# Transposes of queries and keys divided between VectorE and TensorE in a one-core decoder layer

**Profiler page.** The page is one execution under the profiler, slowest core; times in us unless marked ns, Lnnn a source line. Parts: engine busy times, 40 slices in busy tenths (PEclk is TensorE's granted clock), DMA queues, the critical chain, the costliest instruction groups (busy, mean ns, idle before and its releaser), DMA issues.

```text
span 1371.0 us, 17278 instructions
## 1 busy us (share of the span) xinstructions
PE 1363.4 (99%) x6591; PEld 1144.5 (83%) x6591; DVE 796.3 (58%) x869; ACT 622.4 (45%) x713; POOL 20.5 (1%) x35
## 2 busy tenths in 40 slices
PE   9999999999999999999999999999999999999999
PEld 7888888888888888888888888888888888888887
DVE  5566555444675756699865656444445656544543
ACT  5545445455444444444544444434334444444342
POOL 1111000000000000000000000000000000000000
PEclk9999999999999999999999999999999999999999
DMA  8555554555655556555665555555555555555552
GB/s 278 186 187 182 184 183 154 171 167 168 240 199 192 184 184 204 185 173 205 197 201 185 184 184 190 203 189 188 199 195 185 184 188 190 193 195 184 197 202 92
DMA packets 132550, 258.74 MB, mean 189 GB/s; under 512 B 6250, under 2 KB 8340, under 8 KB 132244
## 3 DMA queue, kind: packets, MB, share of 16 engines
q1 hardware_dynamic: 130336, 257.97, 56.6%
q10 hardware_dynamic: 2164, 0.09, 0.1%
HBM read 255.94 MB, written 2.10 MB: 188 GB/s over the span
## 4 chain that ended last, share of the span: by engine, by line
PE 95%; DVE 4%; issue 1%; DMA 0%; ACT 0%; SPq 0%; DVEq 0%; ACTq 0%
PE ps L896 22%; PE ps L898 22%; PE ps L897 22%; PE ps L911 17%; PE ps L915 9%; DVE ps L769 2%; DVE w_lo L603 1%; PE ps L927 1%; DMA rows<-in_x_dram 0%; PE ps L947 0%; DVE gate L756 0%; PE ps L995 0%; PE ps L1052 0%; PE ps L1014 0%; PE ps L1015 0%
## 5 line engine op out<-in xcount | busy, mean ns | idle before, releaser
L603 DVE TENSOR_TENSOR w_lo<-raw,w_hi 128x1024 fp32r<-128x1024 f32 x480 | 585.3, 1225 | 530.5 <-ACT w_hi L364 528.9
L364 ACT ACTIVATE w_hi<-raw 128x1024 fp32r<-128x1024 f32 x480 | 507.2, 1061 | 671.8 <-PE ps L898 483.5
L911 PE MATMUL ps<-xT,w_hi 128*128 128x512 f32 x1024 | 319.2, 395 | 0.0
L896 PE MATMUL ps<-w_hi,xT 128*128 128x512 f32 x640 | 255.0, 398 | 1.6 <-DVE w_lo L603 1.5
L898 PE MATMUL ps<-w_hi,xT 128*128 128x512 f32 x640 | 249.6, 390 | 0.0
L897 PE MATMUL ps<-w_lo,xT 128*128 128x512 f32 x640 | 249.3, 389 | 0.0
L915 PEld LDWEIGHTS ps<-xT,w_lo 128*128 128x128 f32 x1024 | 190.0, 188 | 43.9
L915 PE MATMUL ps<-xT,w_lo 128*128 128x256 f32 x1024 | 198.9, 278 | 0.0
L911 PEld LDWEIGHTS ps<-xT,w_hi 128*128 128x128 f32 x1024 | 157.2, 189 | 1.4
L896 PE MATMUL ps<-w_hi,merged 128*128 128x512 f32 x384 | 149.5, 389 | 0.3 <-DVE w_lo L603 0.3
L896 PE MATMUL ps<-w_hi,branch 128*128 128x512 f32 x384 | 149.5, 389 | 0.0
(11 more groups left out here) (175 smaller groups left out, 628.3 us busy)
## 6 DMA issues: line engine op xcount, KB each, us to landing
raw<-in_w_in_dram SPq DMA_DIRECT2D x79, 1024.0 KB, 5.1
raw<-in_w_up_dram SPq DMA_DIRECT2D x64, 1024.0 KB, 5.4
raw<-in_w_down_dram SPq DMA_DIRECT2D x64, 1024.0 KB, 5.0
raw<-in_w_out_dram SPq DMA_DIRECT2D x16, 1024.0 KB, 5.0
raw<-in_w_branch_b_dram SPq DMA_DIRECT2D x8, 1024.0 KB, 5.2
raw<-in_w_branch_a_dram SPq DMA_DIRECT2D x8, 1024.0 KB, 5.0
rows<-in_x_dram SPq DMA_DIRECT2D x8, 256.0 KB, 8.4
rows<-in_x_dram SPq DMA_DIRECT2D x1, 2048.0 KB, 7.8
```

Of the source, the lines that this page charges most:

```text
L364: act.activation(w_hi[:, k % RING, :, :], raw[:, k // 2, KH * (k % 2):KH * (k % 2) + KH, :], ACT.Copy).then_inc(hi_made, 1)
L603: dve.tensor_tensor(w_lo[:, k % RING, :, :], raw[:, k // 2, KH * (k % 2):KH * (k % 2) + KH, :], w_hi[:, k % RING, :, :].bitcast(F32), ALU. ...
L896: pe.matmul(o, hi, w_hi[:, s, i, :], start=first, stop=False)
L911: return pe.matmul(ps[:, q0 + j, :], w_hi[:, s, i, P * j:P * j + P], xT[:, t, :, :].rearrange("p a c -> p (a c)"), start=t == 0, stop=t == ...
```

**Starting point.**

| | before |
|---|---|
| time, median of 3 runs | 1372.6 us (1372.34 to 1373.04) |
| the profiled execution's own time | 1372.74 us |
| its span | 1371.0 us |
| granted TensorE clock | 1.00 |
| TensorE matmul busy | 1363.4 us, 99% |
| VectorE busy | 796.3 us, 58% |
| ScalarE busy | 622.4 us, 45% |
| GpSimd busy | 20.5 us, 1% |
| HBM traffic | 188 GB/s over the span |
| chain that ended last | PE 95%, DVE 4%, issue 1% |

**Reference program.**

```
proj = rms_norm(x, norm_mix) @ w_in                    # 2048 x 10248
qa, ka, va, oa, if_pre, qb, kb, vb, gates = split(proj)
h_a = rms_norm(mlstm_chunkwise(qa, ka, va, ig, lf)) * sigmoid(oa)   # 4 heads, q and k 128 wide, v 256
h_b = moba_attention(rms_norm(qb), rms_norm(kb), vb)                # 8 heads, 128 wide, ALiBi, causal
merged = g_A * (h_a @ W_A) + g_B * (h_b @ W_B)
x = x + merged @ W_out
x = x + relu(rms_norm(x, norm_mlp) @ W_up)**2 @ W_down              # 2048 x 8192, 8192 x 2048
```

**Modification.** Three places.

- The attention branch's queries (i = 0 and 1) are turned by VectorE in the jobs of H = 8i+15 and 8i+16, in two groups of eight instructions; its keys (i = 2 and 3) are still turned by TensorE.
- The recurrent branch's queries and keys, four sets of two heads, are turned by VectorE in the jobs of H = 62+5i and 63+5i. TensorE did it after half step 60+5i.
- The transposes of the merged sets, in two groups of eight at half steps 28 and 29 of a set, are now in groups of 6, 5 and 5 at 28, 29 and 30; `merged_hi` and `merged_lo` move from 30 to 31.

A VectorE instruction turns, within each 32x32 block, 32 partitions by 32 columns; 16 of them make a set, and each covers 256 columns (128 for the recurrent heads).

```diff
 (ScalarE, both places)
-                if H == hn(0) + 30:
+                if H == hn(0) + 31:
                     merged_hi(0)
 (VectorE)
+            def turn_blocks(dst, src, first, last, done=None):
+
+                dst = dst.rearrange("p (t m c) -> p m t c", m=M, c=P)
+                src = src.rearrange("p m (t c) -> p m t c", c=P)
+                for block in range(first, last):
+                    r, q = 32 * (block // 4), 32 * (block % 4)
+                    turned = dve.transpose(dst[q:q + 32, :, :, r:r + 32], src[r:r + 32, :, :, q:q + 32])
+                if done is not None:
+                    turned.then_inc(done, 1)
...
+                    if i < 2 and H == 8 * i + 15:
+                        dve.wait_ge(nat_scaled, i + 1)
+                        if i == 1:
+                            dve.wait_ge(if_dve, 2)
+                        turn_blocks(banks(4 + 2 * i, 6 + 2 * i), nat[i], 0, 8)
+                    if i < 2 and H == 8 * i + 16:
+                        turn_blocks(banks(4 + 2 * i, 6 + 2 * i), nat[i], 8, 16, qk_turned)
+                    if H == 62 + 5 * i:
+                        b = 6 + i // 2
+                        dve.wait_ge(kept[b % 2], b // 2 + 1)
+                        dve.wait_ge(qk_kept, 4 + i)
+                        if i == 0:
+                            dve.wait_ge(if_dve, 6)
+                        turn_blocks(ps[:, 7, :], nat[b % 2][:, :, S * (i % 2):S * (i % 2) + S], 0, 8)
+                    if H == 63 + 5 * i:
+                        b = 6 + i // 2
+                        turn_blocks(ps[:, 7, :], nat[b % 2][:, :, S * (i % 2):S * (i % 2) + S], 8, 16, qk_turned)
...
                 if i == 28:
                     dve.wait_ge(mg_made, n + 1)
-                    turn_quarters(4, gate[:, 0, :, :], (0, 32))
+                    turn_blocks(banks(4, 6), gate[:, 0, :, :], 0, 6)
                 if i == 29:
-                    turn_quarters(4, gate[:, 0, :, :], (64, 96), mg_turned)
+                    turn_blocks(banks(4, 6), gate[:, 0, :, :], 6, 11)
+                if i == 30:
+                    turn_blocks(banks(4, 6), gate[:, 0, :, :], 11, 16, mg_turned)
 (TensorE)
                 for i in range(4):
-                    if p == 8 * i + 12:
+                    if i >= 2 and p == 8 * i + 12:
                         pe.wait_ge(nat_scaled, i + 1)
-                        if i == 1:
-                            pe.wait_ge(if_dve, 2)
...
                         turn_rows(4 + 2 * (i % 2), range(4), nat[i % 2], qk_turned)
-                    if p == 60 + 5 * i:
-                        b = 6 + i // 2
-                        pe.wait_ge(kept[b % 2], b // 2 + 1)
-                        pe.wait_ge(qk_kept, 4 + i)
-                        if i == 0:
-                            pe.wait_ge(if_dve, 6)
-                        turn_rows(7, range(2 * (i % 2), 2 * (i % 2) + 2), nat[b % 2], qk_turned)
```

More of the change, by code:

```diff
@@ L539, in _ @@
                         keep_gate(n, 1)
-                    if i == 30:
+                    if i == 31:
                         merged_hi(n)
@@ L761, in gated_a @@
                                   ALU.add).then_inc(mg_made, 1)
[L763 to L771, removed]
             def turn_merged(n, i):
@@ L825, in _ @@
                         dve.wait_ge(kept[i % 2], 15 + i // 2)
-                        turn_quarters(4 if i < 3 else 0, x2, (0, 32))
+                        turn_blocks(banks(4, 6) if i < 3 else banks(0, 2), x2, 0, 8)
                     if H == 8 * (B_OUT + i) + 13:
-                        turn_quarters(4 if i < 3 else 0, x2, (64, 96), x2_turned)
+                        turn_blocks(banks(4, 6) if i < 3 else banks(0, 2), x2, 8, 16, x2_turned)
                     if H == 8 * (B_OUT + i) + 14:
```

**Forecast.** The prediction took TensorE, busy 99% of the span, to bound the kernel. It summed 1372.6 - 3.5 (transposes) - 2.3 (merged waits) = 1366.8 us, between 1364.5 and 1370.0.

**Outcome.** Change in run time: -0.38%.

The kernel after took 1367.72 us, the median of 6 runs (1366.74 to 1369.10), against 1372.83 us for the kernel before on the same chips (6 runs). The ratio is 0.9962, 95% interval 0.9950 to 0.9975: 5.1 us faster, with an interval of 3.4 to 6.9 us.

A forecast was written before the change was run, and what follows sets the result against it.

The forecast's parts named there:

- The transposes: TensorE's chain: removing two groups of eight transposes (0.87 us each) and four of four (0.44 us each) saves 3.5 us.
- The merged waits: Merged sets: TensorE loses 0.57 us in each of four; groups of 6, 5, 5 should remove these waits, 2.3 us.
- No new wait: VectorE taking on the removed work: its backlog stays within about 5.0 us, so TensorE gets no further wait.
- the ring: Between VectorE and TensorE: lets VectorE fall about 5.0 us behind for nothing, judged from the crowded merged steps.
- The forecast of 4.5 us of overload: First branch's attention queries: two VectorE steps of 4.98 us overload it by 4.5 us, which just fits.
- The recurrent heads: Their 32x128 VectorE transposes: estimated 0.3 us each, 2.4 us a step, leaving VectorE about 3 us behind at worst.
- The rival: Recurrent batches: small transposes cost 0.456 us, six batches stall TensorE some 1.5 us each, ending at 1376 us; slower: 0.05.

**Why the prediction was right, and what it missed.**

The main cause of the 5.1 us is that TensorE never rests in this kernel (99% busy), so that taking 32 transposes off it makes the kernel about 3.5 us shorter: two groups of eight at 0.88 and 0.89 us, four groups of four at 0.44 or 0.45. With the queries and keys moved alone the kernel was 3.3 us faster; with 32 transposes of a constant put back at other places it lost 3.4 us again. The second part is the regrouping of VectorE's transposes for the four merged sets from 8 and 8 to 6, 5 and 5, which removed four waits of TensorE and brought one: 1.85 us when done alone. (A half step below is one slice of 256x512 weights: VectorE splits it, and TensorE does 12 matmuls with it.)

- **The transposes, forecast 3.5 us.** The starts of the same matmuls in the two traces step down by 3.54 us at the places of the transposes. The chain's durations for them (0.87 us for eight) were their true cost, since the matmuls on both sides close up to the usual 0.23 us. A single such record shows 0.27 us, and eight records would add up to 2.2 us; they overlap, so only the distance of the neighbours counts. The Trainium skill ("TensorE: Matmul & The Clock Gate", Part 4) gives about 275 ns for one 128x128 bf16 transpose in one kernel's context. The records of this trace, in float32, come to much the same, 0.272 us each, but back to back one costs 0.11 us (0.88 us for eight).
- **The merged waits, forecast 2.3 us.** Four times 0.56 us went, 2.24 us. Taking the distance of the starts around the wait, not the 0.28 us that the record shows as idle, was needed to get this right: the starts around it show the other 0.28 us.
- **"No new wait": this step failed.** One new wait came, at the seventh half step of the first output block. The prediction followed the splits of weights, which had room in every step, and not the second product of the crowded steps, the low part of the merged set. The four sets' low parts are first read in the first output block, and that half step is the first that needs the last set, soon after it is made. With the third group of transposes and the copy one half step later, it came about 0.3 us late, once, for 0.50 us. Made in two halves, with a signal each, it came in time and the wait was gone.
- **VectorE can take the work, since the ring of four half steps between it and TensorE lets it fall about 5.0 us behind.** This held. VectorE's lead is the time from the end of its split of a half step to TensorE's start on it. The tightest place is the second half of the attention queries, shown below. The split of half step 24 ends at 85.24 us, and TensorE starts that half step at 86.21. The split of half step 22 had ended at 75.19, with TensorE at 80.77: 5.6 us of lead before, 1.0 after two crowded steps. The forecast of 4.5 us of overload was right; 4.6 were used.
- **The recurrent heads, forecast 0.3 us for a small transpose.** A 32x128 transpose took 0.323 us, eight of them 2.68 us instead of 2.4. VectorE's lead stayed above 4 us there, because TensorE's steps with attention work last longer (3.2 us on average between half steps 61 and 76). The rival, that small ones cost as much as large ones (0.456 us) and each batch stalls TensorE, is refuted by the 0.323 us and by TensorE's waits, none of which lies at a batch.

VectorE around the tightest place in the kernel after (L603 is the split, L621 the transpose):

```profile
73.96 1.23 DVE L603 TENSOR_TENSOR w_lo<-raw,w_hi 128x1024 fp32r<-128x1024 f32 x1 [0.36 <-ACT w_hi L364]
75.22 3.73 DVE L621 STREAM_TRANSPOSE ps<-attn 32x256 f32<-32x256 f32 x8
78.97 1.23 DVE L603 TENSOR_TENSOR w_lo<-raw,w_hi 128x1024 fp32r<-128x1024 f32 x1
80.22 3.75 DVE L621 STREAM_TRANSPOSE ps<-attn 32x256 f32<-32x256 f32 x8
84.01 1.23 DVE L603 TENSOR_TENSOR w_lo<-raw,w_hi 128x1024 fp32r<-128x1024 f32 x1
```

There is no idle time ahead of the last four: VectorE works without a break for 11 us, with more to do in a half step (4.98 us) than TensorE has (2.72 us), and TensorE does not wait once. One of the eight groups of small transposes:

```profile
190.55 2.68 DVE L621 STREAM_TRANSPOSE ps<-attn 32x128 f32<-32x128 f32 x8
```

The sum of the steps that the traces show is 3.54 + 2.24 - 0.50 = 5.3 us, and 5.6 us with the small differences that follow each step (3.68 + 2.48 - 0.56). The median moved by 5.1 us, with an interval of 3.4 to 6.9 us. The forecast of 5.8 us is so close to the 5.6 us in part by luck: it left out the new wait, and it also left out what each removed piece gave beyond its own two matmuls. The profiled execution moved by only 4.5 us in span, as a load of weights landed late and held TensorE up by 0.93 us, ahead of anything that was changed.

**What to carry to other kernels.**

When one engine is busy all the time, each instruction taken off it is worth the distance that its neighbours close up, and another engine may take the work, even where for some microseconds it has more to do than the first, as long as the ring between them has more lead than the crowded steps use up. Work that is spread over one more step leaves the last step later: look up every reader of its result, above all the first block after a loop, and not only the queue that was relieved. To see where a microsecond went, subtract the starts of the same matmuls in two traces; the difference moves only where time was won or lost, and shows half a microsecond that the medians hide.

**What the runs showed of the hardware.**

- A VectorE transpose of 32x128 took 0.323 us and one of 32x256 took 0.456 us. The 128 further columns cost 0.133 us, 1.04 ns each, and what is left, 0.19 us, is paid per instruction (worked out from these two sizes). The Trainium skill ("VectorE: DVE Perf Modes", the section on the errata, that ops pay a fixed extra latency per instruction) states a cost of a fixed part plus the free size at 0.96 GHz, with a measured fixed part of about 150 cycles for a copy. The trace agrees on the slope, since 1/0.96 is 1.04 ns; those 150 cycles, 0.156 us at that clock, are less than the 0.19 us of these transposes from SBUF to PSUM.
- The wait of TensorE for VectorE's signal cost 0.56 us over two matmuls where the profile records 0.28 us idle, and 0.50 us where it records 0.23 us. With what the next matmuls add it was 0.62 and 0.56 us.
- The third load of weights landed at 15.29 us in one profiled execution and at 12.68 to 14.23 us in the five others; only in that one did TensorE wait for it, and the whole execution moved by 0.93 us. The times before and after each agree with themselves only within about 2 us, so single executions do not settle a half microsecond.
